# Further blocks between experts 27 and 28, and the last expert's rows placed in PSUM by products

### What does this kernel compute?

```python
h_lat = modulate(rmsnorm(x_lat, norm_ffn[l]), mod_l[3], mod_l[4])
# layer 0: 512 tokens (latent and context); layer 1: the 256 latent ones
grp = argmax(h @ w_group + b_group)            # one of 4 groups of 8 experts
top_p, top_i = top_k(softmax(e_logits[grp]), 2)
gate = p_grp * top_p / sum(top_p)
y_e = (silu(h @ w1[e]) * (h @ w3[e])) @ w2[e]  # w1, w3: 1024 x 512; w2: 512 x 1024
y = sum over the token's two experts of gate * y_e
x_lat = x_lat + mod_l[5] * y                   # layer 0: x_ctx likewise, mod_c[5]
# then layer 1's mixer on norm(x), or the end of the first block:
x = rmsnorm(x_lat, final_norm)
# and the second block begins
z = rmsnorm(x, pre_mix_g) @ w_in
```

### Which lines change?

The loop over the experts is cut at 28: experts 0 to 27, then the block of conditional code, then experts 28 to 31. The weights of a further block are loaded before those of expert 28, into six ring slots kept for them; within the block the queue also issues nine loads of the second part. Expert 31's result is not sent. Its rows of `y_rows` are filled with zeros at the start, the other results are loaded from `y_rows` through ring slots behind the last weights, and each token's pair is added before and right after the last result is made. x of latent tokens is put in PSUM by products with the identity while expert 31 runs; a 0/1 matrix (token of the slot against token) times expert 31's result adds that result there, and the tail adds the pairs to these banks (for context tokens x is added on VectorE). In layer 0 the products that spread the gates of layer 1, which stood before the first norm, now stand in groups among the steps of the tail.

```diff
+CUT = 28
+AHEAD = 9
...
-        for e in range(1, 31):
-            up(e)
-            down(e - 1)
+        of_y = [(self.next_slot + SLOTS - len(y_tiles) + i) % SLOTS for i in range(len(y_tiles))]
+        for first, end in ((0, CUT), (CUT, 32)):
+            up(first)
+            for e in range(first + 1, min(end, 31)):
+                up(e)
+                down(e - 1)
+            if first == 0:
+                down(CUT - 1)
+                spare = [(slot, self.in_slot[slot][-1]) for slot in islice(slots, 6 if len(y_tiles) == T_ALL else 7)]
         down(30)
+        slots = (slot for slot in slots if slot not in of_y)
         up(31)
         down(31)
-        return [(slot, self.in_slot[slot][-1]) for slot in (next(slots) for _ in range(6))]
+        chunks = range(len(self.chunks), len(self.chunks) + len(of_y))
+        for y, slot in zip(y_tiles, of_y):
+            self.plan_slot(y, (4, BANK), iter([slot]))
+        self.lodged.update(chunks)
+        return spare, chunks
...
+            for sem, n in self.needs.get(self.issued, ()):
+                sp.wait_ge(sem, n)
...
-def load_results(k, l, y, y_rows):
-    for sent in k.y_sent:
-        k.nc.sync.wait_ge(sent.sem, sent.n)
-    of_tile = y_rows.rearrange("(i p c h) n -> i p (c h n)", p=P, c=2, h=2)
-    return [k.load("sp", f"y_got{l}_{i}", [(a, of_tile[i])]) for i, a in enumerate(y)]
...
+class LastBlock:
+    BANKS = {0: (0, 2), 1: (4, 6), 2: (5, 7), 3: (1, 3)}
+    def __init__(self, k, n_tiles, y_chunks, rows, y_sb, gather_from, number):
+        self.k, self.n, self.y_chunks, self.number = k, n_tiles, y_chunks, number
+        self.y, self.slots = y_sb[:, 1, :], gather_from[:, 31:32]
+        self.place = rows[:, 1, 0:n_tiles * P]
+        self.minus, self.token = (rows[:, 1, BANK + a:BANK + b] for a, b in ((0, 2 * n_tiles), (2 * n_tiles, 2 * n_tiles + 1)))
+        self.added, self.pairs = {}, {}
+    def table(self, stored):
+        k, v, n = self.k, self.k.nc.vector, 2 * self.n
+        wait_for(v, now(stored))
+        chain(v, k.dve_step, v.tensor_copy(self.token, self.slots))
+        chain(v, k.dve_step, v.tensor_scalar(self.minus, self.number[:, 0:n], -float(SLOT), self.token, ALU.mult, ALU.add))
+        k.sel_made.mark(v.tensor_tensor(
+            self.place.rearrange("p (a s) -> p a s", s=SLOT), self.minus.unsqueeze(2).to_broadcast([P, n, SLOT]),
+            self.number[:, 0:SLOT].unsqueeze(1).to_broadcast([P, n, SLOT]), ALU.is_equal))
+        self.made = now(k.sel_made)
+    def x_first(self, x, i, h):
+        self.k.nc.tensor.matmul(self.k.psum[:, self.BANKS[i][h], :], self.k.ident[:], x[:, i, h * BANK:(h + 1) * BANK],
+                                start=True, stop=False)
+    def add_last(self, *tiles, holder=None):
+        k, pe = self.k, self.k.nc.tensor
+        wait_for(pe, self.made + self.weighed)
+        for i in tiles:
+            for h in range(2):
+                lanes = slice(SLOT * h, SLOT * (h + 1))
+                if holder is not None:
+                    pe.wait_ge(*holder[self.BANKS[i][h]])
+                k.tensor_done.mark(pe.matmul(k.psum[:, self.BANKS[i][h], :], self.place[lanes, i * P:(i + 1) * P],
+                                             self.y[lanes, :], start=i >= T_LAT, stop=True))
+                self.added[i, h] = now(k.tensor_done)
+    def results(self):
+        return self.k.take(self.k.nc.vector, 4, BANK).rearrange("p j n -> p (j n)")
+    def add_pair(self, i):
+        k, y = self.k, self.results()
+        chain(k.nc.vector, k.dve_step, k.nc.vector.tensor_tensor(y[:, 0:D], y[:, 0:D], y[:, D:2 * D], ALU.add))
+        self.pairs[i] = y[:, 0:D]
+    def landed(self):
+        _, _, _, slot, _, times = self.k.chunks[self.y_chunks[-1]]
+        return [(self.k.slot_full[slot].sem, 16 * times)]
+    def bank(self, i, h):
+        wait_for(self.k.nc.vector, self.added[i, h])
+        return self.k.psum[:, self.BANKS[i][h], :]
+    def emptied(self, holder, i, h, ins):
+        self.k.dve_evac.mark(ins)
+        holder[self.BANKS[i][h]] = now(self.k.dve_evac)[0]
+    def done(self, *tiles):
+        for i in tiles:
+            self.k.used(self.k.tensor_done.n, self.y_chunks[i])
...
         def add(i):
-            wait_for(dve, now(loaded[i]))
-            chain(dve, k.dve_step, nc.vector.tensor_tensor(one(i), one(i), other(i), ALU.add))
-            chain(dve, k.dve_step, nc.vector.tensor_tensor(one(i), one(i), x[:, i, :], ALU.add))
+            for h in range(2):
+                c = slice(h * BANK, (h + 1) * BANK)
+                last.emptied(flow.holder, i, h, nc.vector.tensor_tensor(one(i)[:, c], one(i)[:, c], last.bank(i, h), ALU.add))
...
-        k.pump_to = k.taken + 6 * 32
+        first_chunk = k.taken
+        k.pump_to = first_chunk + 6 * CUT
...
-            work = first_blocks(k, l, work, picks, xg, (gather, gather_block), send, weighed, routed, h_stored, control, control_at, more)
-            further_blocks(k, t, l, more, xg, (gather, gather_block), send, weighed, control, spare, work, by_lane)
-    return y_rows
+            if l:
+                xg = k.in_ring(spare[6][0], 2, D)[0:SLOT]
+            last = LastBlock(k, n_tiles, y_chunks, rows, work[4], gather_from, tables["number"])
+            work, second_part = first_blocks(k, l, work, picks, xg, (gather, gather_block), send, weighed, routed, h_stored, control,
+                                             control_at, more, x, last, spare)
+            further_blocks(k, t, l, more, xg, (gather, gather_block), send, weighed, control, spare, work, by_lane,
+                           first_chunk + 6 * CUT + AHEAD)
+            second_part()
+            k.needs[y_chunks[0]] = now(*k.y_sent, k.blank_sent)
+            k.pump_to = None
+            k.pump()
+    return last
...
-    loaded = load_results(k, 0, y, y_rows)
-    wait_for(nc.gpsimd, now(loaded[-1]))
+    wait_for(nc.gpsimd, last.landed())
     late_loaded = load_late()
-    k.pump()
-    spread_gates(k, 1, mods, gates, (0,))
     load_root_table(k)
-    one, other = (lambda i: y[i][:, 0:D]), (lambda i: y[i][:, D:2 * D])
+    one = lambda i: scaled[i]
     flow, normed = Flow(k, ()), {}
     flow.holder = list(k.holder)
     added = {}
-    def add_pair(i):
-        wait_for(dve, now(loaded[i]))
-        chain(dve, k.dve_step, nc.vector.tensor_tensor(one(i), one(i), other(i), ALU.add))
-    def add_to_x(i):
-        k.dve_step.mark(nc.vector.tensor_tensor(x[:, i, :], x[:, i, :], one(i), ALU.add))
-        added[i] = now(k.dve_step)
+    def add_x(i):
+        chain(dve, k.dve_step, nc.vector.tensor_tensor(x[:, i, :], x[:, i, :], last.pairs[i], ALU.add))
+    def add_last(i):
+        for h in range(2):
+            c = slice(h * BANK, (h + 1) * BANK)
+            rest = last.pairs[i] if i < T_LAT else x[:, i, :]
+            last.emptied(flow.holder, i, h, nc.vector.tensor_tensor(x[:, i, c], rest[:, c], last.bank(i, h), ALU.add))
+            added[i, h] = now(k.dve_evac)
...
-        add_pair(i)
-        add_to_x(i)
-        squares(i)
+    spread = spread_jobs(k, 1, mods, gates, (0,))
+    add_last(0)
+    squares(0)
+    add_last(1)
+    for i in range(2):
+        flow.group(*spread[i], bank=(1, 3)[i])
+    squares(1)
     router.modulate(flow)
+    last.add_last(2, 3, holder=flow.holder)
     parts = scaled_rows(0)
-    add_pair(2)
+    last.add_pair(2)
     turn(0, parts)
-    add_to_x(2)
+    last.done(0, 1)
+    for i in range(2, 4):
+        flow.group(*spread[i], bank=(0, 2)[i - 2])
+    add_x(2)
+    add_last(2)
     squares(2)
-    add_pair(3)
-    add_to_x(3)
+    last.add_pair(3)
+    add_x(3)
+    add_last(3)
     squares(3)
     parts = scaled_rows(2)
-    return flow, normed, lambda: turn(1, parts), late_loaded
+    def turn_context():
+        turn(1, parts)
+        last.done(2, 3)
+    return flow, normed, turn_context, late_loaded
...
+                if e == E - 1:
+                    if which == 1 and k0 == 0:
+                        pe.wait_ge(k.y_made.sem, y0 + E - 1)
+                    last.x_first(x, which, k0 // 4)
...
-        for e in range(E):
+        for e in range(first, end):
...
-            if 1 <= e < E - 1:
+            if first < e < E - 1:
                 down(e - 1)
...
-        down(E - 1)
+        down(end - 1)
...
+            if e == 1:
+                wait_for(dve, blank_at)
...
             if e == E - 1:
                 result(e - 1)
+                prepare(e)
+                last.table(h_stored)
...
+        if end == E:
+            last.add_pair(0)
+            result(E - 1)
+            last.weighed = now(k.y_made)
+            last.add_pair(1)
+        else:
+            prepare(end - 1)
+            result(end - 1)
...
+            wait_for(pool, blank_made)
+            k.blank_sent.mark(send(y_sb[:, 1, :], E - 1), 16)
+        for e in range(first, min(end, E - 1)):
...
+    k.behind("pool", routed)
+    k.pool_step.mark(nc.gpsimd.memset(y_sb[:, 1, :], 0.0))
```

(151 more changed lines are left out.)

25 lines of the change are left out of this document (11 added, 14 removed).

### What does the profiler show before the change?

How to read it: one execution, slowest core, us unless ns; L and a number is a source line. 1 busy time by engine, 2 the same in 40 slices (tenths; PEclk the granted TensorE clock), 3 DMA queues, 4 the chain that set the end, 5 groups by cost and what they waited for, 6 DMA issues and landing times. The chain is left out here.

```text
span 2234.1 us, 28085 instructions
## 1 busy us (share of the span) xinstructions
PE 2078.2 (93%) x11520; PEld 1279.8 (57%) x11520; DVE 850.8 (38%) x1754; ACT 344.9 (15%) x818; POOL 163.0 (7%) x191
## 2 busy tenths in 40 slices
PE   7999989999999977998899999997799989989998
PEld 3556536565556534445555555543585468858873
DVE  2266544222222224647322222221578850224245
ACT  2255222000000003017200000000230131021000
POOL 4000000000000001000000000000112200000000
PEclk9999999999999998999899999999899999999999
DMA  9365739999999989123699999997743434434441
GB/s 312 114 266 236 302 146 351 420 421 421 420 421 421 420 342 288 61 102 122 254 421 421 420 420 420 419 420 305 259 124 115 151 119 149 149 126 132 151 168 40
DMA packets 139175, 601.52 MB, mean 269 GB/s; under 512 B 15513, under 2 KB 19297, under 8 KB 83232
## 3 DMA queue, kind: packets, MB, share of 16 engines
q1 hardware_dynamic: 129824, 585.08, 67.2%
q0 software_dynamic: 8240, 11.33, 1.7%
q10 hardware_dynamic: 976, 3.22, 0.4%
HBM read 589.58 MB, written 21.24 MB: 273 GB/s over the span
## 5 line engine op out<-in xcount | busy, mean ns | idle before, releaser
L825 PE MATMUL psum<-h_t,ring 128*128 128x256 f32 (+1 forms) x1424 | 311.3, 381 | 4.5 <-ACT ff_hid L3603 2.3
L825 PEld LDWEIGHTS psum<-h_t,ring 128*128 128x128 f32 (+1 forms) x1424 | 270.2, 190 | 45.4 <-issue 3.6
L3402 PE MATMUL psum<-ring,h_t 128*64 128x256 f32 x2016 | 235.1, 383 | 9.5 <-DMA ring<-in_expert_w_dram 8.1
L3402 PEld LDWEIGHTS psum<-ring,h_t 128*64 128x64 f32 x2016 | 140.6, 137 | 86.4 <-issue 12.8
L3402 PE MATMUL psum<-wide,h_t 128*64 128x256 f32 x1472 | 172.6, 385 | 7.4 <-DMA wide<-in_expert_w_dram 6.6
L3402 PEld LDWEIGHTS psum<-wide,h_t 128*64 128x64 f32 x1472 | 102.9, 138 | 65.7 <-DMA wide<-in_expert_w_dram 9.3
L428 PE MATMUL psum<-ring,h_t 128*128 128x512 f32 (+1 forms) x320 | 121.2, 539 | 2.1 <-DVE dil_v L779 2.0
L2930 PE MATMUL psum<-gates,h_row_tiles 128*128 128x256 f32 (+1 forms) x512 | 104.8, 359 | 1.3 <-DVE gates L2918 1.3
L2930 PEld LDWEIGHTS psum<-gates,h_row_tiles 128*128 128x128 f32 x512 | 85.6, 190 | 20.4 <-issue 10.4
L2958 DVE TENSOR_SCALAR h_t<-psum,lane_mods 128x128 f32<-128x128 f32 x120 | 43.7, 406 | 139.4 <-PE psum L2930 139.4
L428 PEld LDWEIGHTS psum<-ring,h_t 128*128 128x128 f32 x320 | 57.8, 193 | 62.7 <-issue 58.9
(11 more groups left out here) (718 smaller groups left out, 2828.2 us busy)
## 6 DMA issues: line engine op xcount, KB each, us to landing
ring<-in_expert_w_dram SPq DMA_DIRECT2D x182, 1024.0 KB, 21.8
wide<-in_expert_w_dram SPq DMA_DIRECT2D x138, 1024.0 KB, 22.8
ring<-in_ada_w_dram SPq DMA_DIRECT2D x40, 1024.0 KB, 9.7
ring<-in_w_in_dram SPq DMA_DIRECT2D x30, 1024.0 KB, 5.6
wide_last<-in_expert_w_dram SPq DMA_DIRECT2D x22, 1024.0 KB, 23.5
gates<-in_expert_w_dram SPq DMA_DIRECT2D x19, 1024.0 KB, 26.4
ring<-in_diff_w_in_dram SPq DMA_DIRECT2D x12, 1024.0 KB, 19.6
ring<-in_w_gate_dram SPq DMA_DIRECT2D x12, 1024.0 KB, 5.1
```

Source lines behind the costliest of these rows:

```text
L825: mm = k.nc.tensor.matmul(banks[i][0:h, 0:n_rhs], w[:, j, b:b + h], rhs(k0 + j), start=(k0 + j == 0), stop=(k0 + j == k_tiles - 1))
L3402: mm = nc.tensor.matmul(bank[64 * half:64 * half + SLOT, 0:256], xt[:, k0 + j, :], w[:, j, 256 * half:256 * half + 256], start=(k0 + j == ...
```

### How long did it take before?

| what | value |
|---|---|
| median of 3 runs | 2234.02 us (2230.27 to 2238.05) |
| span of the profiled execution | 2234.1 us |
| TensorE busy | 2078.2 us, 93% of the span |
| VectorE busy | 850.8 us, 38% |
| ScalarE busy | 344.9 us, 15% |
| mean DMA rate | 269 GB/s over the span |
| mean granted TensorE clock | 0.978 of full speed |

### What did the forecast say?

The prediction took expert weights to bound the kernel while experts run and TensorE elsewhere. Gains of 10.5 us (layer 1) and 8 (layer 0), less 9 for the stops, made 9.5 us: 2224 us, range 2213 to 2234.

### Did it help?

Run time stayed within half a per cent, up by 0.19%.

The changed kernel takes 2238.65 us (median of 20 runs, 2231.81 to 2242.01) against 2234.2 us (20 runs) before: ratio 1.0019, 95% interval 1.0011 to 1.0028. It is slower by 0.2%; 2224 us was forecast, and the range of 2213 to 2234 us does not hold the time.

A forecast was written before the change was run, and what follows sets the result against it.

The forecast's parts named there:

- 10.5 us out of layer 1's end: Layer 1's end: 9.9 us and four 1.2 us additions give way to 1.5 us of products and four 0.7 us half-row additions.
- 9 for the two stops: Between experts 27 and 28 of both layers: the loss left after slack wins back most, 4 to 5 us per layer.
- Where the kernel is bound and what the gaps are worth: Expert weights bound the experts, TensorE the rest; end gaps of 9.9 us (layer 1) and 10.2 (layer 0) count one for one.
- The gain of 8 us in layer 0: Layer 0's end: closing the 10.2 us gap gains about 8, as half the gate spreading moves before the projection.
- the gate products that move into this tail: Layer 0's tail: half of 5.75 us of gate spreading, hidden under the load before, moves in front of the projection.
- four products with the last result: After the last result, at the ends of the expert loops: four products, estimated at 1.5 us.
- The stop between experts 27 and 28: Each layer: TensorE stands still some 10 us and runs a few slower us after; 4 to 5 us are left.
- The slack: Last four experts: TensorE's spare time of about 2 us per expert wins back most of the stop.
- the loads quite go on: At the stop between experts 27 and 28: the DMA has nine loads ahead and goes on.
- The strongest way to the other side: Both stops: TensorE's gaps are not weight waits, neither stop is won back, later loads fall behind; about 2242 us.

### Why was the forecast wrong?

Forecast were 9.5 us less: 10.5 us out of layer 1's end and 8 out of layer 0's, less 9 for the two stops. Measured were 4.5 us more. The gaps did close. The main cause is that the change puts three new pieces on TensorE's path that the sum did not have: a wait for a PSUM bank in layer 0's tail, the products that put x in PSUM while expert 31 runs, and a wait for the further block's rows. Undone one at a time in the changed kernel (2238.65 us), they give 2230.9 us (two context tiles exchange their PSUM banks), 2232.3 us (x is added on VectorE) and 2235.5 us (the rows are gathered two experts sooner). With all three undone the kernel takes 2227.2 us, 0.3% faster than before.

1. *Where the kernel is bound and what the gaps are worth: right in layer 1.* The sum took 9.9 us of send, barrier and load, and part of the additions, out of layer 1's end: 10.5 us. From the last result to the second block's first product it is 14.46 us now and was 25.24 us: 10.8 us.

2. *The gain of 8 us in layer 0: wrong.* The way from the last result to the first projection fell from 22.40 to 17.80 us only, and the stretch behind it grew from 84.43 to 87.47 us: 1.6 us in all. The forecast priced the gate products that move into this tail, but did not ask which PSUM bank the projection would use first. It is one that holds a context tile's sum, which VectorE empties as the last thing it does there, so TensorE stands still for 4.42 us; the granted clock behind the wait is 0.50, and the first 32 products take 15.70 us. With the banks exchanged the wait is 0.72 us, the clock is 1.00, the products take 13.98 us, and the two stretches together are 7.1 us shorter. The tail alone is then 14.10 us, 8.3 us less than before, so that the 8 us would have been right without this wait. The Trainium skill (TensorE: Matmul & The Clock Gate, What's actually happening) says that a gate sets this clock by how busy the engine has been of late; the trace agrees for these two waits, with 0.50 behind the long one and 1.00 behind the short one.

3. *The term that was left out: the products for x.* The forecast counted four products with the last result (1.5 us; they take 1.99 us) and none for x. Each of the four that put x in PSUM holds TensorE for 1.06 us (829.69 to 830.75 us in the trace of the change). Expert 31's hidden part takes 12.4 us with them and 7.7 us without, in layer 0. They would be free if TensorE waited for weights there, but behind the stop it no longer does: from 793.67 us to the end of layer 0's experts its timeline shows no wait that ends with a load.

4. *The stop between experts 27 and 28, 4 to 5 us left per layer: near in layer 0 by luck, too much in layer 1.* With the cut alone, and results sent and loaded as before, the kernel takes 2237.5 us, 3.5 us more than before. The last result is 5.2 us later in layer 0 and 0.9 us later in layer 1, and each tail is 1.8 or 1.9 us shorter, since the last result no longer has the conditional code behind it. The slack, the time for which TensorE waits for loads of weights, was forecast well, at 2 us per expert over four experts: in the kernel before TensorE waits for loads for 9.7 us in all there in layer 0 and for 7.5 us in layer 1. So it wins back nearly all of layer 1's stop, in which TensorE stands still for 8.2 us. In layer 0 most of the loss is the wait for the further block's rows (4.54 us in the whole change), which the forecast did not have: with the cut alone and these rows gathered sooner the last result is 1.5 us late, 3.6 us less, and the kernel takes 2232.8 us, the time of before. Nor do the loads quite go on in layer 0's stop, as was forecast: they fall to 361 and 239 GB/s in the two windows of 10 us from 780 us on, between windows of over 420, but no wait for a load follows.

5. *The strongest way to the other side* was that no stop is won back, because TensorE's gaps are its own: 2242 us. The time came near, the mechanism did not hold: the gaps before were waits for loads, and the stop is won back, but for 1.5 and 0.9 us, once the rows are there in time.

6. *What would have been left.* The three single gains, 7.8, 6.4 and 3.1 us, add up to 17 us; together they give 11.4. In the five stretches of the profiles they are 7.1, 5.0 and 3.7 us and 12.2 together, so 3.5 us are missing. Their traces show where most of it goes in layer 0: the first products with the last result take 1.4 us longer than with x on VectorE alone, the 16 turns of q 1.3 us longer than with the banks exchanged alone. VectorE's wait for the load of the results before it makes the last result (2.55 us in layer 0 and 3.68 us in layer 1, since it adds the first pair ahead of it) is there with x on VectorE alone too (1.94 and 3.75 us). It limits what undoing the products for x gives, and what a later place for that addition would bring was not tried. Even so mended, the kernel gains 5.7 us on the kernel before in the same rounds (2232.9 us), where 9.5 were forecast.

By stretches, the whole change costs 9.7 us (layer 0) and 5.3 us (layer 1) up to the last result, where 9 were forecast in all, and gains 1.6 and 10.8 us behind it, where 8 and 10.5 were forecast: 2.6 us more than before. Of the 15.0 us up to the last results the cut alone makes 6.0; the other 8.9 us are, nearly all, the eight products for x of both layers at 1.06 us, the term that stood at nothing. The other 1.9 us of the spans lie elsewhere and were not traced to a cause.

### What carries over to other kernels?

When work is moved off a gap at a stage's end, list everything that the receiving stretch gets in exchange, and price each item against the engine that is the bound *there after the change*: slack measured while an engine waits for weights is gone once a stop has put it behind its weights. Products and additions kept in PSUM hold banks; look up which bank the next stage asks for first and who empties it. A gather or load that feeds a moved block must move by as much as the block.

### What did the runs show of the hardware?

- A wait cost more than its length: 4.42 us of standing still went with a granted clock of 0.50 afterwards (1.2 GHz, half of the full 2.4), and 32 products took 15.70 us, not 13.98. The 16 turns about 35 us behind the start of the projection ran at 0.50 as well, behind an idle time of 2.22 us that left the clock at 1.00 with the banks exchanged and in the kernel before (3.60 against 1.94 us). They took 3.5 to 3.6 us in all three kernels with the long wait and 1.94 us in four without it, but 3.22 us with all three costs undone, without the long wait, so what decides the clock there stays open. The line of the whole change:

```profile
899.22 3.60 PE L869 MATMUL psum<-ident,diff_q 128*128 128x128 f32 x16 [2.22 <-DVE diff_q L1471]
```

- Leaving the conditional block took 9.2 us from the further block's last result to the next product (784.48 to 793.67 us), while weights were being loaded; behind the last expert, with nearly nothing being loaded (4 to 7 GB/s), it took 4.8 us before (837.46 to 842.25 us). The kernel lets the block end only when its send has landed. The Trainium skill (DMA: Bandwidth & Descriptors, Latency and other measured facts) gives a longer access time of the memory under load; the two exits agree in direction, but no run here took the send away from the exit.
- With the block of conditional code empty (layer 1), TensorE still stood still for 8.29 us at the stop, in which expert 27's result is made and its send issued as well. Its timeline after the change, the last product of expert 27 and the first of expert 28:

```profile
1500.19 3.65 PE L3563 MATMUL psum<-wide,hid_room 128*64 128x512 f32 x16 [0.88 <-DVE hid_room L3469]
1512.13 3.68 PE L3553 MATMUL psum<-ring,h_t 128*64 128x256 f32 x16 [8.29 <-PEq L3591]
```

Its first 16 products behind the stop took 3.68 us, where 16 of the same shape took 1.95 us from 1519.23 us on; the granted clock was 0.50 from 1507 to 1512 us.
